# Linear attention of the second layer: paired chunk states, zero-padded first queries, and a reordered schedule around them

## The diff under test

The states of chunks 0 and 1 are issued in one block, with matmuls alternating between the two row halves. The first output tile uses queries padded with zeros (QZ: zeros for chunk 0, the queries of chunk 1 behind them) as one 128-wide matmul; the second tile does its two score matmuls first and the four half-width ones after them. GpSimd clears QZ and ScalarE fills it. Around it, the order is changed: at some times a weight piece's high and low parts are made ahead of the other work; the root-mean-square chain, one transpose of the first layer, two dot products and the decays come later; the decay's subtraction is split from the scan; three constant loads and the spread of the first layer's u move to other places or queues.

```diff
-AT_SB_TURN = {70: ((0, 0),), 71: ((0, 2),), 81: ((1, 0),), 82: ((1, 2),)}
+AT_SB_TURN = {70: ((0, 0),), 74: ((0, 2),), 81: ((1, 0),), 82: ((1, 2),)}
+PARTS_FIRST = ((127, 155, 157), (123, 125, 155, 157))
-AT_DOT0 = (82, 86, 90, 94, 98, 112, 116, 120) + ...
+AT_DOT0 = (82, 86, 90, 94, 98, 116, 118, 120) + ...
-AT_GLA = {"rank": 117, "gate": 118, "ln": 121, "scan": 123, "decay": 126,
+AT_GLA = {"rank": 117, "gate": 118, "ln": 121, "scan": 123, "decay": 127,
...
+        QZ = Arena(4096).take(4, 128)
...
-            def gla_states(c):
-                ti, pr = c // 2, slice(64 * (c % 2), 64 * (c % 2) + 64)
+            def gla_states(*chunks):
                 for h2 in range(2):
-                    ps = take(("gst", c, h2), GLA_SS.of(c, h2))
+                    ps = {c: take(("gst", c, h2), GLA_SS.of(c, h2)) for c in chunks}
...
                     for j in range(2):
                         h = 2 * h2 + j
-                        ins = nc.tensor.matmul(ps[:, 256 * j:256 * j + 256], KD[pr, ti, 128 * h:128 * h + 128],
-                                               V1[pr, ti, 256 * h:256 * h + 256], start=True, stop=True)
+                        for c in chunks:
+                            ti, pr = c // 2, slice(64 * (c % 2), 64 * (c % 2) + 64)
+                            ins = nc.tensor.matmul(ps[c][:, 256 * j:256 * j + 256], KD[pr, ti, 128 * h:128 * h + 128],
+                                                   V1[pr, ti, 256 * h:256 * h + 256], start=True, stop=True)
...
             def gla_values(ti, h2):
...
+                if ti == 0:
+                    pe.wait_ge(*GLA_QZ.of("q"))
+                o = [ps[:, 256 * j:256 * j + 256] for j in range(2)]
                 for j in range(2):
                     h = 2 * h2 + j
-                    o = ps[:, 256 * j:256 * j + 256]
-                    nc.tensor.matmul(o, ST[:, ti, 128 * h:128 * h + 128], V1[:, ti, 256 * h:256 * h + 256], start=True,
-                                     stop=True, skip_group_check=True)
-                    if ti:
-                        nc.tensor.matmul(o[0:64, :], QD[:, h, 128:192], SS[:, 1, h, :], start=False, stop=True,
-                                         skip_group_check=True)
-                    ins = nc.tensor.matmul(o[64:128, :], QD[:, h, 128 * ti + 64:128 * ti + 128], SS[:, 2 * ti, h, :],
-                                           start=False, stop=True, skip_group_check=True)
+                    nc.tensor.matmul(o[j], ST[:, ti, 128 * h:128 * h + 128], V1[:, ti, 256 * h:256 * h + 256], start=j == 0,
+                                     stop=ti == 1, skip_group_check=True)
+                    if ti == 0:
+                        ins = nc.tensor.matmul(o[j], QZ[:, h, :], SS[:, 0, h, :], start=False, stop=True,
+                                               skip_group_check=True)
+                if ti == 1:
+                    for j in range(2):
+                        h = 2 * h2 + j
+                        for r in range(2):
+                            ins = nc.tensor.matmul(o[j][64 * r:64 * r + 64, :], QD[:, h, 128 + 64 * r:192 + 64 * r],
+                                                   SS[:, 1 + r, h, :], start=False, stop=True, skip_group_check=True)
...
-                if time in AT_GLA["states"]:
-                    gla_states(AT_GLA["states"].index(time))
+                if time == AT_GLA["states"][0]:
+                    gla_states(0, 1)
+                if time == AT_GLA["states"][2]:
+                    gla_states(2)
...
+                if time in PARTS_FIRST[0]:
+                    for n in made.get(time, ()):
+                        hi(n)
...
+                if time == AT_GLA["scores"][0]:
+                    act.wait_ge(*GLA_QZ0.of("zero"))
+                    act.wait_ge(*GLA_K_V.of("q", 1))
+                    copy(QZ[:, :, 64:128], QD[:, :, 64:128]).then_inc(*act.mark(GLA_QZ, "q"))
...
+                    lo(n0 + 2)
                     turned(l, 1, 2)
                     turned(l, 1, 3)
-                    lo(n0 + 2)
...
+                if time in PARTS_FIRST[1]:
+                    for n in made.get(time, ()):
+                        lo(n)
...
-                if time == 2 * groups["zr"]["at"] + 2:
+                if time == 2 * groups["zr"]["at"] + 4:
                     rstd(1, slice(0, 2))
                     rows(1)
+                if time == AT_GLA["scan"] + 2:
+                    gla_rest()
...
-            nc.gpsimd.dma_start(GM, const("glamask")).then_inc(l_gm, 16)
-            nc.gpsimd.dma_start(RES, const("reset")).then_inc(l_res, 16)
-            nc.gpsimd.dma_start(WGT[0:16, :], t["gla_w_gate"][0]).then_inc(l_wg, 16)
+                if time == 2 * groups["zr"]["at"] + 12:
+                    nc.gpsimd.memset(flat(QZ), 0.0).then_inc(*pool.mark(GLA_QZ0, "zero"))
...
-                    if at_ == 10:
-                        u_spread()
+                    if at_ in (10, 12, 14, 16):
+                        u_spread((at_ - 10) // 2)
+                    if at_ == 2 * groups["zr"]["at"] + 4:
+                        sp.wait_ge(*read(groups["zr"]["at"] + 1))
+                        nc.sync.dma_start(WGT[0:16, :], t["gla_w_gate"][0]).then_inc(l_wg, 16)
+                        nc.sync.dma_start(RES, const("reset")).then_inc(l_res, 16)
+                        nc.sync.dma_start(GM, const("glamask")).then_inc(l_gm, 16)
```

More of the change, by code:

```diff
@@ L106 @@
 AT_SB_GATE = (64, 77)
-AT_SB_TURN = {70: ((0, 0),), 71: ((0, 2),), 81: ((1, 0),), 82: ((1, 2),)}
+AT_SB_TURN = {70: ((0, 0),), 74: ((0, 2),), 81: ((1, 0),), 82: ((1, 2),)}
 AT_GELU = {"square": 72, "cube": 73, "tanh": 75, "y": 76, "hi": 80, "lo": 81}
 AT_GLU = 84
+PARTS_FIRST = ((127, 155, 157), (123, 125, 155, 157))
 AT_GLU_OUT = (89, 90)
-AT_DOT0 = (82, 86, 90, 94, 98, 112, 116, 120) + tuple(130 + 4 * i for i in range(8))
-AT_GLA = {"rank": 117, "gate": 118, "ln": 121, "scan": 123, "decay": 126,
+AT_DOT0 = (82, 86, 90, 94, 98, 116, 118, 120) + tuple(130 + 4 * i for i in range(8))
+AT_GLA = {"rank": 117, "gate": 118, "ln": 121, "scan": 123, "decay": 127,
           "keys": (142, 143), "states": (145, 146, 147), "scores": (148, 149), "values": (150, 151, 152, 153),
@@ L571, in program @@
         GLA_KD = events("gla_kd", L2)
+        GLA_QZ0, GLA_QZ = events("gla_qz0", ["zero"]), events("gla_qz", ["q"])
         GLA_ST = events("gla_st", L2)
@@ L960, in gla_states @@
                         h = 2 * h2 + j
-                        ins = nc.tensor.matmul(ps[:, 256 * j:256 * j + 256], KD[pr, ti, 128 * h:128 * h + 128],
-                                               V1[pr, ti, 256 * h:256 * h + 256], start=True, stop=True)
-                    ins.then_inc(*told("gst", c, h2))
+                        for c in chunks:
+                            ti, pr = c // 2, slice(64 * (c % 2), 64 * (c % 2) + 64)
+                            ins = nc.tensor.matmul(ps[c][:, 256 * j:256 * j + 256], KD[pr, ti, 128 * h:128 * h + 128],
+                                                   V1[pr, ti, 256 * h:256 * h + 256], start=True, stop=True)
+                            if j == 1:
+                                ins.then_inc(*told("gst", c, h2))
             def gla_values(ti, h2):
@@ L1617, in scalar_program @@
                     yt_hi_scaled(YTh, 2 * h, lambda j: go[:, j:j + 1], "gla", h)
-                for n in made.get(time, ()):
+                for n in () if time in PARTS_FIRST[0] else made.get(time, ()):
                     if n in held:
@@ L2177, in gla_scan, with gla_rest @@
                     *dve.mark(GLA_SC, "g"))
+            def gla_rest():
                 ei, ed = (x[:, :, :].rearrange("p a (c l) -> p (a c) l", l=64) for x in (EI, ED))
@@ L2447, in vector_program @@
                     yt_lo_scaled(YTl, YTh, 2 * h, lambda j: go[:, j:j + 1], "gla", h)
-                for n in made.get(time, ()):
-                    lo(n)
-                if time == 2 * groups["zr"]["at"] + 2:
+                if time not in PARTS_FIRST[1]:
+                    for n in made.get(time, ()):
+                        lo(n)
+                if time == 2 * groups["zr"]["at"] + 4:
                     rstd(1, slice(0, 2))
                     rows(1)
+                if time == AT_GLA["scan"] + 2:
+                    gla_rest()
             for l in range(2):
@@ L2716, in dot_load, with u_spread @@
                     s_dot[i % 2], 16)
-            def u_spread():
+            def u_spread(b):
                 sp.wait_ge(*GA.of("u", 1))
[L2721 to L2724, removed]
+                for q in range(4):
+                    nc.sync.dma_start(U4[32 * b:32 * b + 32, 4 * q:4 * q + 4, :],
+                                      UT[32 * q:32 * q + 32, :, 64 * (3 - b):64 * (3 - b) + 64]).then_inc(l_u4, 16)
             xv = t["x"][0].rearrange("(t p) n -> p t n", p=P)
```

## The program it belongs to

```python
q_dec = qc * jnp.exp(g)
k_inv = kc * jnp.exp(-g)
k_dec = kc * jnp.exp(g_last[:, :, None] - g)
scores = jnp.einsum('bnthk,bnshk->bnhts', q_dec, k_inv)
scores = jnp.where(mask, scores, 0.0)
o_intra = jnp.einsum('bnhts,bnshv->bnthv', scores, vc)

def step(state, inp):
    qd, kd, vv, gl = inp
    o = jnp.einsum('bthk,bhkv->bthv', qd, state)
    state = jnp.exp(gl)[..., None] * state + jnp.einsum('bthk,bthv->bhkv', kd, vv)
    return state, o
...
x = x + (rms_norm(o, gla_o_norm_g[i]) * jax.nn.silu(z)) @ odd_w_out[i]
```

## Where the time went without the edit

| | us |
|---|---|
| median of 3 runs | 1035.11 (1033.6 to 1035.14) |
| the profiled execution's own time | 1033.46 |
| its span in the profile | 1031.6 |
| TensorE matmul busy | 999.1 (97%) |
| VectorE busy | 733.1 (71%) |
| ScalarE busy | 571.3 (55%) |
| GpSimd busy | 213.2 (21%) |

### One profiled run, no edit

One profiled execution on the slowest core, in us unless ns is written; L12 is line 12 of the kernel. 1 busy time (PEld: TensorE's weight loads), 2 busy tenths in 40 slices (PEclk: granted clock), 3 DMA queues, 4 the chain that ended last, 5 costly groups with the idle time before them and its releaser, 6 DMA issues.

```text
span 1031.6 us, 13855 instructions
## 1 busy us (share of the span) xinstructions
PE 999.1 (97%) x5308; PEld 847.9 (82%) x5308; DVE 733.1 (71%) x1178; ACT 571.3 (55%) x893; POOL 213.2 (21%) x206
## 2 busy tenths in 40 slices
PE   6999999998999999999999999999999999999996
PEld 5778889886978788888888888868888888888884
DVE  7984946977658768778777586674667556768666
ACT  6668577657437655555554354555555545444543
POOL 5800070010000005423226100010665000620000
PEclk9999999999999999999999999999999999999998
DMA  7543433767746489875656446545777445544551
GB/s 268 168 139 103 142 124 103 247 210 253 243 122 188 149 296 317 302 260 199 196 180 184 143 146 199 175 154 186 245 240 226 117 153 177 183 159 144 183 183 41
DMA packets 56178, 192.07 MB, mean 186 GB/s; under 512 B 8576, under 2 KB 8832, under 8 KB 56112
## 3 DMA queue, kind: packets, MB, share of 16 engines
q1 hardware_dynamic: 52272, 179.53, 53.9%
q0 software_dynamic: 3408, 11.18, 3.2%
q10 hardware_dynamic: 432, 0.49, 0.1%
HBM read 189.59 MB, written 1.05 MB: 185 GB/s over the span
## 4 chain that ended last, share of the span: by engine, by line
PE 87%; DVE 9%; ACT 2%; issue 1%; DMA 0%; POOL 0%; ACTq 0%; DVEq 0%
PE G L669 15%; PE G L671 15%; PE G L695 15%; PE G L670 14%; PE G L697 7%; DVE WL L1692 2%; PE B L629 2%; PE B L1016 1%; PE G L725 1%; PE G L727 1%; PE G L726 1%; PE G L678 1%; PE G L680 1%; PE G L681 1%; PE B L996 1%
## 5 line engine op out<-in xcount | busy, mean ns | idle before, releaser
L1692 DVE TENSOR_TENSOR WL<-RAW,WH 128x1024 fp32r<-128x1024 f32 (+2 forms) x294 | 364.9, 1243 | 194.9 <-ACT WH L1147 194.3
L1147 ACT ACTIVATE WH<-RAW 128x1024 fp32r<-128x1024 f32 (+2 forms) x294 | 308.4, 1051 | 220.6 <-PE G L671 137.5
L669 PE MATMUL G<-WH,HT 128*128 128x512 f32 (+2 forms) x556 | 224.9, 404 | 8.9 <-DVE WL L1692 8.7
L695 PE MATMUL G<-HT,WH 128*128 128x512 f32 x640 | 226.9, 399 | 0.0
L671 PE MATMUL G<-WL,HT 128*128 128x512 f32 (+2 forms) x556 | 215.2, 387 | 0.0
L670 PE MATMUL G<-WH,HT 128*128 128x512 f32 (+2 forms) x556 | 214.3, 385 | 0.0
L697 PE MATMUL G<-HT,WL 128*128 128x256 f32 x640 | 179.4, 280 | 0.0
L695 PEld LDWEIGHTS G<-HT,WH 128*128 128x128 f32 x640 | 120.2, 188 | 29.7 <-issue 0.5
L669 PEld LDWEIGHTS G<-WH,HT 128*128 128x128 f32 x556 | 105.1, 189 | 32.1 <-DVE WL L1692 9.6
L671 PEld LDWEIGHTS G<-WL,HT 128*128 128x128 f32 x556 | 104.8, 189 | 21.3
L697 PEld LDWEIGHTS G<-HT,WL 128*128 128x128 f32 x640 | 120.8, 189 | 0.6 <-issue 0.5
(11 more groups left out here) (371 smaller groups left out, 1487.5 us busy)
## 6 DMA issues: line engine op xcount, KB each, us to landing
RAW<-in_w_in SPq DMA_DIRECT2D x176, 512.0 KB, 3.8
RAW<-in_even_w_in SPq DMA_DIRECT2D x40, 512.0 KB, 3.5
AR<-in_w_ada_t SPq DMA_DIRECT2D x32, 512.0 KB, 4.6
RAW<-in_odd_w_in SPq DMA_DIRECT2D x16, 512.0 KB, 4.3
AR<-in_w_ada_g POOLq DMA_DIRECT2D x32, 256.0 KB, 4.2
RAW<-in_w_proj_ret SPq DMA_DIRECT2D x16, 512.0 KB, 3.5
RAW<-in_w_out SPq DMA_DIRECT2D x16, 512.0 KB, 3.5
RAW<-in_even_w_out SPq DMA_DIRECT2D x12, 512.0 KB, 4.3
```

What stands on the lines that cost most here:

```text
L669: nc.tensor.matmul(o, xh, wh, start=begins, stop=False)
L695: nc.tensor.matmul(o[:, :], wh[:, c], flat(HT[:, k, :, :]), start=k == 0, stop=False, skip_group_check=True)
L1147: return nc.scalar.activation(out_, ps, ACT.Copy, **kw)
L1692: vt(wl, raw, wh.bitcast(F32), ALU.subtract).then_inc(*dve.mark(LO, n))
```

## Expected

The prediction took TensorE, busy 97% of the span, to bound the kernel. States 1.3, outputs 1.7 and waits 3 us sum to 6 us, so 1029 us, with a range of 1025 to 1034 us.

## On the chip

Faster: a run takes 0.94% less time than it did.

| | before | after |
|---|---|---|
| median | 1035.12 us | 1024.88 us (1024.8 to 1025.15, 4 runs) |
| profiled execution: time, span | 1033.46, 1031.6 us | 1024.8, 1023.0 us |
| TensorE matmul busy | 999.1 us | 994.5 us |

The ratio over the runs is 0.9906, with a 95% interval of 0.9893 to 0.9919; the medians are 10.2 us apart and the two traces 8.6 us. The runs of before lie mostly in two groups, near 1033.6 and near 1035.1 us, and the profiled one is of the lower; this is taken up under the experiments.

What follows compares the result with a forecast made beforehand.

Steps and rivals of the forecast that it cites:

- TensorE bounds the kernel, so what leaves its order shows at the end: Whole kernel: TensorE is busy 97% of the span, so time removed from its order or waits shows nearly whole.
- The states: State blocks: two chunks alternating between row halves run together, so one block of three goes, 1.9 us, counted as 1.3 us.
- the doubt: State blocks: row halves running together was seen only for column halves, so it got two chances in three.
- The outputs: Output blocks: like matmuls in a row save 0.5 us in each of two blocks, 0.35 us in two later; 1.7 us.
- The waits: TensorE's waits for low parts (4.8 us) and a bank (1.0 us): 3 us of 5.8 saved, part coming back.
- The way to the other side: Late square-root chain holds up rank transposes, gate and scan; 4.8 us waits double, row halves serialize: about 1037 us; slower 0.07.

## Afterwards

### Why the prediction was right in direction and too small in size

The forecast was 1029 us, 6 us less than before, with a range of 1025 to 1034. Measured were 1024.88 us, 0.12 us under that range's lower end, and 1026.35 us when the changed kernel was run again. The main cause of the gain is the new order of the work around the matmul blocks (weight parts made first, one transpose and VectorE's other work later): with that order alone and the old matmul blocks, the first attention scores of the third layer start 4.87 us earlier. The matmul blocks give the rest: alone they bring 4.95 us, 1.11 us of it a side effect on a VectorE operation, told under the waits, that the new order has as well, so 3.8 us of their own. Together 8.7 us are seen in the trace. By terms: the prediction had 1.3 us for the states, 1.7 for the outputs and 3 for the waits; measured were 2.1, 2.0 and 4.9 - 0.3. All three were too small, so no error hid another.

**TensorE bounds the kernel, so what leaves its order shows at the end: right.** With one transpose put back to its old place the third layer began 1.26 us later than in the changed kernel, some 275 us behind that transpose; with the scan put back ahead of the weight parts 1.55 us were lost, and 1.54 of them were still missing 190 us later.

**The states: right, and the doubt was unneeded.** I took one block of 1.92 us with two chances in three, 1.3 us. Two chunks on the two row halves took 1.93 us where one takes 1.92, and the states gave 2.1 us, since with a block goes the longer matmul behind it too (0.32 us for 0.12). The Trainium skill, in TensorEngine Tiling (Array Packing), Key Properties, says that different tiles can load weights and multiply in parallel; the trace agrees, with 1.93 us for two row halves.

**The outputs: right.** I took 1.7 us; 12.37 us of the stretch became 10.36, so 2.0. A first block fell from 2.22 to 1.72 us, a second one from 2.23 to 1.87, and the weight stream that follows a first block starts with a matmul of 0.16 us for 0.36, a term that I left out. The same page says there that a change of the tiling mode drains the engine; the trace agrees, with 0.63 us for a full-width piece behind a half-width one and 0.43 us for the same piece behind a full-width one.

**The waits: the term that was mis-sized.** I took 3 of the 5.8 us, because "VectorE's work isn't less, only later, so part of the waits will come back". The new order gained 4.9 us, and nothing came back: the order alone still had its 4.87 us at the third layer. The 0.3 us that the whole change gives back behind the outputs come with the shorter blocks, which give them back without the new order too. Of the 4.9 us, 4.1 are waits and 0.8 are the stops and restarts that went with them (a wait of 1.02 us cost 1.26 us with the transpose put back), which the sum left out. The rest of the step failed in two things. First, VectorE's work ahead of the low part was in fact less. In the kernel before, an operation of the square-root chain (VectorE's small steps for the root-mean-square norm) on 128x2 elements took 1.55 us, held while GpSimd cleared the masked scores; with that clearing put off and nothing else changed in the kernel before, the operation took 0.17 us and the gate matmuls started 1.35 us earlier. In the changed kernel the operation takes 0.17 us as well, for two reasons: counted from the start of the first layer's last state-space output block, which lies ahead of the change, the chain runs 0.8 us later and the clearing 2.5 us earlier, since GpSimd gets there 1.5 us sooner and no longer issues three loads ahead of it. The clearing in the kernel before, and then in the changed one (start us, us, engine, line, operation):

```profile
231.14 0.97 POOL L2662 MEMSET AR<- 128x1024 f32 x1
```

```profile
228.58 0.96 POOL L2690 MEMSET AR<- 128x1024 f32 x1
```

VectorE's timeline of the changed kernel:

```profile
230.08 1.23 DVE L1713 TENSOR_TENSOR WL<-RAW,WH 128x1024 fp32r<-128x1024 f32 x1 [0.32 <-ACT WH L1161]
231.22 0.15 DVE L1767 TENSOR_TENSOR SM<-SM 128x2 f32<-128x2 f32 x1
231.41 0.17 DVE L1769 TENSOR_SCALAR SM<-SM 128x2 f32<-128x2 f32 x1
...
233.66 0.17 DVE L1795 TENSOR_SCALAR SM<-SM 128x2 f32<-128x2 f32 x1
233.73 1.22 DVE L1713 TENSOR_TENSOR WL<-RAW,WH 128x1024 fp32r<-128x1024 f32 x1
```

The low part goes first and the whole chain ends at 233.8 us, where before it ended at 234.4 us without that part. That is 0.6 us sooner only because TensorE and with it VectorE are 1.26 us ahead by the transpose; with the transpose put back the chain ends 0.7 us later than before, counted from that same block, and the gate matmuls still start 2.08 us earlier. Second, work that is put off costs something only if VectorE has no idle time before the next deadline. It had idle time, which is read from the trace and was not tried alone: in the kernel before it was busy 1.13 of 5 us from 241 us on. That is the third of the engines' times in this row of the busy times by stretch, behind TensorE's matmuls and weight loads:

```profile
241.00:246.00 5.00, 5.00 (x24) 3.90 (x22) 1.13 (x1) 4.65 (x7) 0.00 (x0) 1.00 0.88 316
```

By stretch, the 4.9 us are 1.26 us of the transpose (1.0 us of wait and the restart), 1.55 us of the scan, both measured by putting them back, and the remaining 2.1 us at the opening of the second layer, from the square-root chain and the low parts ahead of transposed tiles. In the kernel before, putting off the clearing was worth 1.35 us of these 2.1; what the new place of the chain adds to that wasn't tried alone.

**The way to the other side: it didn't happen.** The chain put off was to hold up the rank transposes, the gate and the scan. In the changed kernel TensorE waits 0.6 us at the opening of the second layer and then not at all until behind the outputs, and the gate started 3.28 us earlier.

**What was not in the sum.** The medians of the first comparison are 10.2 us apart, those of a second one 7.2 (ratio 0.9929, 0.9913 to 0.9946), the traces 8.6. The profiles show two things that come and go with the execution: TensorE's granted clock at half for some 3.5 us at 62 us, worth 1.6 us, in four of eight, and a wait of 1.1 us in the third layer in two, once in the unedited change. The granted clock of whole runs fits the first: three of the four runs of before in the first comparison lie near 1035.1 us, where other runs of that kernel have 0.995 or 0.996, and ten of thirteen in the second lie below 1034.5, most with 0.997 or 0.998, while three of the four runs of the change there have 0.995. Its runs of 1024.8 to 1025.15 us against before's group at 1033.6 give 8.45 to 8.8 us, where the traces give 8.6.

### What to carry to other kernels

Before work in front of a critical transfer is counted as "only moved", look in the trace for idle time of that engine up to the next deadline, and for operations of it that take many times their usual duration: here what held one vanished when it and the clearing moved apart. Where TensorE is the bound, try pairing matmuls on half of the array's rows with the other half (2.1 us here) and sorting matmuls of unlike shape (2.0 us here). For differences of 1 to 2 us in a kernel of 1000, compare the starts of blocks against a common block shortly ahead of the change, rather than medians.

### What the runs showed of the hardware

A VectorE operation on 128x2 float32 elements with a scalar took 1.55 us instead of 0.17 beside GpSimd's clearing of 128x1024 elements, and ended within 0.05 us of its end. With the clearing put off it took 0.17 us. In the changed kernel another one of this kind took 0.73 us and ended within 0.05 us of the end of the same clearing, which there runs from 228.58 to 229.54 us. That one held up nothing that the trace shows: the low part behind it, which doesn't need its result, started 0.07 us after it. VectorE's timeline of that kernel:

```profile
228.84 0.73 DVE L2444 TENSOR_SCALAR SM<-SM 128x2 f32<-128x2 f32 x1
228.90 0.85 DVE L1713 TENSOR_TENSOR WL<-RAW,WH 128x672 fp32r<-128x672 f32 x1
```

In the kernel with the new matmul blocks alone the operation of the square-root chain took 0.44 us and ended 0.1 us before the recorded start of the first clearing. GpSimd's spans in a profile are rough, so what held it there stays open. Four operations on 128x2 elements with two tensors, which ran wholly beside the large clearing in that kernel, took 0.16 us each. The Trainium skill, in the GPSIMD Engine Reference, Key points, says that GpSimd shares its SBUF interfaces with VectorE, with contention for VectorE instructions in a two-port mode or with two inputs from SBUF; the run with the clearing put off agrees that the two engines contend, with 0.17 us for 1.55. It doesn't show the page's conditions: the held operation reads one tensor, and in which mode it ran no run shows. For two inputs from SBUF the trace differs, as far as a clearing goes: the low part above reads two, ran beside the clearing and took 0.85 us, and 0.85 is the mean of the kernel before too.

TensorE's granted clock fell to half (1.2 of 2.4 GHz) at 62 us in four profiled executions and not in four others, of kernels in which TensorE does nearly the same up to there. Ahead of it TensorE was busy 7.15 of 10 us (50 to 60 us) in one that fell and 7.17 in the changed kernel, which didn't; the clock came back at about 65.5 us. In the kernel with the scan put back ahead of the weight parts it was also at half from about 52 to 55.5 us, where TensorE otherwise waits for a low part; the matmul behind that stretch started at 55.89 us for 55.83, so there it cost nothing.
